# Last two gate slabs computed in turns, and key and query loads at other places of ScalarE's queue, in a streaming encoder step on one core

## The chip, the cores and the metric

The kernel runs on one core of one Trainium2 chip. The metric is the device time of one execution in microseconds (us); smaller is better. The five engines of the core run their own instruction streams and wait for each other on semaphores; TensorE's weight loads overlap its matmuls. DMA transfers are issued from the queues of SyncE and ScalarE.

## What is computed

One inference step of a two-layer encoder over 1074 token columns (1024 frames and 16 meta tokens of a new stream, 32 frames of a running one, two pads). Each layer, cut to what matters:

```python
h = rms_norm(x, gains[0])
z = h @ w_in            # q | k | v | indexer | conv B, C, x | gate A | gate B
# branch A: top-k sparse attention over the rotated keys
logits = einsum(q, k) * HEAD_DIM ** -0.5      # masked to the chosen keys
o = softmax(logits) @ v
y_a = o @ w_attn_out
y_b = (cb * conv(cc * cx)) @ w_conv_out
m = sigmoid(ga) * y_a + sigmoid(gb) * y_b
x += rms_norm(m @ w_o)
x += rms_norm(relu(rms_norm(x) @ w_up) ** 2 @ w_down)
```

All matrix products are in fp32 split in a high and a low part, three products each.

## The kernel before

Everything stands with the features on the 128 partitions and the 1074 columns in three pieces of 358. A weight slab is 1024 x 128: eight steps (index `k`) of nine matmuls (three products times three column pieces), 72 in all, which fill three PSUM banks. VectorE, ScalarE, GpSimd and SyncE work around it: SyncE loads the raw slab (`RAW`, L421, 512 KB), GpSimd splits it into its two parts (`W`, L447 and L449), TensorE multiplies (`slab_step`, L565), and ScalarE drains the banks.

The stage of this case lies in each layer between the input projection's last columns and the attention. Sixteen gate slabs (`S_GATE`) are computed in pairs `s` = 0 and 1, which have a weight buffer and a bank triple each (banks 3 to 5 and 0 to 2). ScalarE's `gate` waits for `slab_done`, drains the banks with a sigmoid into `GS` (L1253), and sends `GS` to HBM (L1256). The first fourteen run in a hardware loop, the last two are written out. GpSimd may overwrite a weight buffer when the slab that used it is done, and SyncE's load of the slab after next waits for that split.

The attention's operands lie in memory that the normed input `H` holds until then: `KS`, the keys, over the high part's steps 0 to 4, and the three buffers of `QS`, the queries of one row tile each, over steps 4 to 7. While the last slab runs, TensorE raises `half_h` when its steps 4 and 5 are done, and ScalarE then issues the loads from HBM: `k_load(0)` (the keys of the first row tile, 352 KB), `q_load(0)` (192 KB), `k_load(1)` (two transfers, 512 KB and 32 KB), later `q_load(1)` (512 KB), `k_load(2)` (the remaining keys, 1536 KB) and `q_load(2)` (512 KB). Row tiles come in the order `ORDER`: the short special tile (48 rows) is a = 0, then a = 1 to 8. `k_load(2)` is first needed at a = 3, `q_load(1)` and `k_load(1)` at a = 1, `q_load(2)` at a = 2.

In the attention, `logits` (L828) multiplies queries and keys for one head and one row tile, VectorE masks them and finds the smallest (`mask_row`, L1914), ScalarE takes the exponential (`exponent`, L1297), VectorE divides by the sum (`normalise`, L1923 and L1925), TensorE transposes (`turn_p`, L845), ScalarE copies the transposed tile (`PT`, L1029), and TensorE multiplies by the values (`values`, L857). TensorE's order is written out: for each step it takes the logits that `rows_at` names (two head groups ahead), then the transposes of the next step, then the values. VectorE waits for all stored gates at L1953. Each engine takes its instructions strictly in order. The attention begins on TensorE behind this wait, for both drained gate slabs:

```python
pe.wait_ge(gates_drained, (l + 1) * NGATE + 2)
```

Of the kernel before, what the change touches and what calls it, by code (L numbers as in the profile page):

```python
# [21 lines left out]
ALU, ACT, AX = mybir.AluOpType, mybir.ActivationFunctionType, mybir.AxisListType  # L22
# [9 lines left out]
KT = D_MODEL // P  # L32
# [18 lines left out]
NGATE, NCONV, NMERGE, NWO, NFB = 16, 12, 8, 8, 4  # L51
S_CONV, S_GATE = 0, NCONV
# [104 lines left out]
def build(nc, d):  # L157
    ctx = ExitStack()
    with ctx:
        names = set()  # L160

        def sem(name):
            assert name not in names
            names.add(name)
            return ctx.enter_context(nc.semaphore(name))
# [19 lines left out]
        def own(name, shape, dt):  # L185
            return at(name, shape, dt, region(size(shape, dt)))
# [53 lines left out]
        def prob(PA, i, g):  # L240

            return PA[:, i % 3 * GROUP + g, :] if i % 3 < 2 else PB[:, g, :]
# [42 lines left out]
        cst, _c = {}, 0  # L285
# [3 lines left out]
        SQRT = own("SQRT", [P, 1], F32)  # L289
# [18 lines left out]
        def bank(b, n=3):  # L308
            return PS[:, b:b + n, 0:CW]

        def ch(ap):

            return ap.rearrange("p (c n) -> p c n", c=NCH)
# [12 lines left out]
        slab_done = sem("slab_done")  # L326
# [18 lines left out]
        gates_drained, gates_stored = sem("gates_drained"), [sem("gates_stored0"), sem("gates_stored1")]  # L345
# [30 lines left out]
        half_h = sem("half_h")  # L376
# [9 lines left out]


        ENDS = [u + 1 for u, (_, _, kt) in enumerate(STEPS) if u + 1 == NU or STEPS[u + 1][2] == 0]

        def raw_q(l, k):  # L390
# [162 lines left out]
        def _(pe):  # L553
            def slab(l, i, s, b0, act, ks=range(KT), signal=True):

                ks = list(ks)
                for k in ks:
                    last = slab_step(s, b0, act, k, k == ks[0], k == ks[-1])
                last.then_inc(slab_done if signal else half_done, 1)

            def slab_step(s, b0, act, k, first, last):

                for w, a in ((0, 0), (0, 1), (1, 0)):
                    for c in range(NCH):
                        mm = nc.tensor.matmul(PS[:, b0 + c, 0:CW], W[:, s, w, k, :],  # L565
                                              act[:, a, k, c * CW:(c + 1) * CW],
                                              start=(first and w == 0 and a == 0), stop=(last and w == 1))
                return mm

            def item(w, bank_, j, c, act, ks, first, last):  # L570

                for k in ks:
                    for h, a in ((0, 0), (0, 1), (1, 0)):
                        mm = nc.tensor.matmul(PS[:, bank_, 0:CW], w[:, h, k, :], act[:, a, k, c * CW:(c + 1) * CW],  # L574
                                              start=(k == first and h == 0 and a == 0), stop=(k == last and h == 1))
                return mm
# [35 lines left out]
            def slab_in(l, i):  # L612
                pe.wait_ge(raw_split, l * NRAW + KT + i + 3)
# [33 lines left out]
            for l in range(DEPTH):  # L647
# [137 lines left out]
                with pe.Fori(0, NGATE // 2 - 1) as g:  # L785
                    for s in range(2):
# [1 line left out]
                        pe.wait_ge(conv_drained, l * 8 + 7 + s)  # L788
                        pe.wait_ge(gates_drained, l * NGATE + g * 2 + s + 1)
                        slab(l, g, s, 3 - 3 * s, H)  # L790
                for s in range(2):
                    slab_in(l, S_GATE + NGATE - 2 + s)
                    pe.wait_ge(gates_drained, (l + 1) * NGATE - 1 + s)
                    for k in range(KT):
                        last = slab_step(s, 3 - 3 * s, H, k, k == 0, k == KT - 1)
                        if s and k in (4, 5):
                            last.then_inc(half_h, 1)
                    last.then_inc(slab_done, 1)


                pe.wait_ge(gates_drained, (l + 1) * NGATE + 2)
# [87 lines left out]
                for k in range(KT):  # L889
                    pe.wait_ge(m_hi, l * NMERGE + k + 1)  # L890
                    pe.wait_ge(m_lo, l * NMERGE + k + 1)
                    for c in range(NCH):
                        last = item(W[:, 0], c, 0, c, H, [k], 0, KT - 1)
                        if k == KT - 1:
                            last.then_inc(item_done, 1)
                for n, (j, c) in enumerate(ITEMS):
# [5 lines left out]
                    last = item(WR[:, j - 1], n % 6, j, c, H, range(KT), 0, KT - 1)  # L902
# [68 lines left out]
                for s in range(2):  # L971
                    slab_in(l, S_MLP + 2 + s)
                    pe.wait_ge(up_drained, l * NFB * 8 + 2 + s + 1)
                    for k in range(KT):
                        if s == 0 and k == 4:
                            chunk_broadcast(l, 5)
                        last = slab_step(s, 3 * s, H, k, k == 0, k == KT - 1)
# [12 lines left out]
                for k in range(KT):  # L990
                    pe.wait_ge(a_hi, (l * NFB + NFB - 1) * 8 + k + 1)
                    pe.wait_ge(a_lo, (l * NFB + NFB - 1) * 8 + k + 3)
                    for i in range(NCH):
                        last = item(W[:, 0], i, 0, SIDES[i], A, [k], 0, KT - 1)
# [32 lines left out]
        def _(act):  # L1027
# [82 lines left out]
            for l in range(DEPTH):  # L1110
# [139 lines left out]
                def gate(g, s, rows):  # L1250
                    act.wait_ge(slab_done, l * NDONE + S_GATE + g * 2 + s + 1)
                    act.wait_ge(gates_stored[s], (l * 8 + g + 1) * 16)
                    nc.scalar.activation(ch(GS[:, s, :]), bank(3 - 3 * s), ACT.Sigmoid)\  # L1253
                        .then_inc(gates_drained, 1)
                    act.wait_ge(gates_drained, l * NGATE + g * 2 + s + 3)
                    act.dma_start(rows, GS[:, s, :]).then_inc(gates_stored[s], 16)  # L1256

                def q_load(a):
                    m = ROWS[ORDER[a]]
                    act.dma_start(QS[:, a % 3, :, 0:m].bitcast(F32), d["qs_keep"][ORDER[a], :, :, 0:m])\  # L1260
                        .then_inc(qs_in[a % 3], 16)

                def k_load(i):
                    cols = slice(KEY_PARTS[i][0], KEY_PARTS[i][1])
                    act.dma_start(KS[:, :, KEY0 + cols.start:KEY0 + cols.stop].bitcast(F32),
                                  d["ks_keep"][:, :, cols]).then_inc(ks_in[i], 16)
                    if i == 1:
                        act.dma_start(KS[:, :, 0:N_META].bitcast(F32),
                                      d["ks_keep"][:, :, META0:META0 + N_META]).then_inc(ks_in[i], 16)

                with act.Fori(0, NGATE // 2 - 1) as g:
                    for s in range(2):
                        gate(g, s, d["gates"][bass.ds(g * 2 + s, 1), :, :].rearrange("a p c -> p (a c)"))
                gate(NGATE // 2 - 1, 0, d["gates"][NGATE - 2])
                act.wait_ge(ks_stored, (l + 1) * 9 * 16)
                act.wait_ge(qs_stored, (l + 1) * 9 * 16)
                act.wait_ge(half_h, l * 2 + 1)
# [1 line left out]
                act.wait_ge(half_h, l * 2 + 2)  # L1279
                q_load(0)  # L1280
                k_load(1)
                gate(NGATE // 2 - 1, 1, d["gates"][NGATE - 1])
                q_load(1)
                k_load(2)
                q_load(2)

                def o_hi_copy(i):
                    a, kv = divmod(i, NKV)
# [4 lines left out]
                def exponent(i, g):  # L1293
                    t, c = ORDER[i // NKV], i % 3 * GROUP + g
                    m, row = ROWS[t], prob(PA, i, g)[0:ROWS[t], 0:EXT[t]]
                    act.wait_ge(masked, (l * NGRP + i) * GROUP + g + 1)
                    nc.scalar.activation(row, row, ACT.Exp, bias=LEAST[0:m, c:c + 1], scale=-1.0,  # L1297
                                         accum_out=DEN[0:m, c:c + 1]).then_inc(exp_done, 1)

                for g in range(GROUP):  # L1300
                    exponent(0, g)
                behind = [(1, g) for g in range(GROUP)]
                i = 0
                for u, (a, kv, kt) in enumerate(STEPS):
# [884 lines left out]
```

## Time and profile before

| | us |
|---|---|
| median of 3 runs | 3386.71 |
| lowest, highest | 3384.36, 3388.53 |
| the profiled execution's own time | 3384.59 |
| its span in the profile | 3382.8 |
| TensorE busy (of the span) | 3261.9 (96%) |
| VectorE, ScalarE, GpSimd busy | 1886.0, 772.9, 1125.0 |

The profile is of one execution. The span is the time from its first to its last instruction. TensorE is busy nearly all the time, so what the kernel can lose or gain at a place is what TensorE idles there. The granted share of TensorE's clock over the execution was 0.985.

### The profile page before, as it was taken

Reading aid. Unit: us, or ns where it says so; the run is one execution under the profiler, and the core shown is the slowest. Engines: PE = TensorE matmul, PEld = TensorE weight load, DVE = VectorE, ACT = ScalarE, POOL = GpSimd, SP = SyncE. Lnnn points to the kernel's source line nnn. Section 1 sums busy time; section 2 is a strip of 40 time slices with the busy share of each in tenths; the row PEclk is TensorE's granted clock in tenths of the full one; section 3 lists DMA queues with packets and bytes.
Section 4 is the critical chain, followed back from the end, with each engine's and each line's share of the span. In section 5 each row is a group of like instructions: output and inputs, shape, how many; then the busy total and the mean of one; then the engine's idle time right before and its main releaser. Section 6 shows DMA issues by size and latency. Waiting matters only on the chain.

```text
span 3382.8 us, 48630 instructions
## 1 busy us (share of the span) xinstructions
PE 3261.9 (96%) x19268; PEld 3105.5 (92%) x19268; DVE 1886.0 (56%) x3093; ACT 772.9 (23%) x1370; POOL 1125.0 (33%) x517
## 2 busy tenths in 40 slices
PE   5999999999999999999989999999999999999997
PEld 4989997679999999999979999966899999999997
DVE  6269997735562332415562899977346614233245
ACT  4330114731320100101244201156214201010011
POOL 2023332016343443434420333310263434343360
PEclk9999998999999999999989999989999999999998
DMA  3111223013311111111331112230232111111113
GB/s 132 59 59 49 76 89 114 19 65 113 114 55 44 44 44 44 49 44 44 107 112 57 59 44 88 91 101 13 99 111 94 56 44 44 44 44 44 46 60 105
DMA packets 97867, 230.02 MB, mean 68 GB/s; under 512 B 13024, under 2 KB 54592, under 8 KB 97728
## 3 DMA queue, kind: packets, MB, share of 16 engines
q1 hardware_dynamic: 36448, 126.50, 11.6%
q10 hardware_dynamic: 61280, 101.61, 8.7%
q8 instruction: 94, 1.54, 0.2%
q14 instruction: 45, 0.37, 0.0%
HBM read 176.44 MB, written 51.65 MB: 67 GB/s over the span
## 4 chain that ended last, share of the span: by engine, by line
PE 88%; DVE 5%; ACT 2%; issue 2%; DMA 2%; POOL 1%; ACTq 1%; SPq 0%; DVEq 0%; POOLq 0%
PE PS L565 62%; PE PS L574 8%; PE PS L667 5%; PE PS L857 5%; PE PS L828 3%; PE PS L845 2%; PE PS L737 1%; PE PS L699 1%; DVE X L1624 1%; DVE X L1630 1%; PE PS L681 1%; DVE HN L1579 1%; DMA HN<-in_xT 1%; DMA HN<-x_keep 1%; DVE H L1575 1%
## 5 line engine op out<-in xcount | busy, mean ns | idle before, releaser
L565 PE MATMUL PS<-H,W 128*128 128x358 f32 x8064 | 1329.8, 327 | 0.0
L565 PEld LDWEIGHTS PS<-H,W 128*128 128x128 f32 x8064 | 1327.6, 189 | 0.1
L447 POOL TENSOR_TENSOR W<-RAW,ones 128x1024 fp32r<-128x1024 f32 x184 | 358.7, 1949 | 1634.5 <-PE PS L565 1593.6
L565 PE MATMUL PS<-A,W 128*128 128x358 f32 x4608 | 760.1, 327 | 0.0
L565 PEld LDWEIGHTS PS<-A,W 128*128 128x128 f32 x4608 | 758.7, 189 | 1.5 <-issue 1.5
L449 POOL TENSOR_TENSOR W<-RAW,W 128x1024 fp32r<-128x1024 f32 x184 | 511.7, 2781 | 14.4
L1850 DVE TENSOR_SCALAR_CACHE_REDUCE PASS<-SC,TC,CST 128x400 bf16<-128x400 f32 x372 | 356.1, 1020 | 1.7
L667 PE MATMUL PS<-WQ,H 128*128 128x364 f32 (+1 forms) x1296 | 242.5, 343 | 24.4 <-ACT SB L1029 12.2
L2019 DVE TENSOR_TENSOR SQ<-SQ,RS 128x1074 f32<-128x1074 f32 x64 | 117.8, 1841 | 263.8 <-ACT SQ L1424 257.8
L1424 ACT ACTIVATE SQ<-PS 128x1074 f32<-128x1074 f32 x64 | 68.4, 1069 | 809.5 <-PE PS L565 806.6
L667 PEld LDWEIGHTS PS<-WQ,H 128*128 128x128 f32 (+1 forms) x1296 | 216.1, 188 | 36.8 <-ACT SB L1029 14.7
L2034 DVE TENSOR_TENSOR X<-X,PS 128x1074 f32 x32 | 40.8, 1274 | 306.6 <-PE PS L565 306.6
L2021 DVE TENSOR_TENSOR SQ<-SQ 128x1074 f32<-128x1074 f32 x64 | 205.8, 3216 | 2.2
L857 PE MATMUL PS<-PT,V 128*128 128x512 f32 (+3 forms) x368 | 193.5, 609 | 1.3 <-ACT PT L1029 1.3
L574 PE MATMUL PS<-A,WD 128*128 128x358 f32 x1008 | 168.0, 327 | 0.0
L574 PE MATMUL PS<-H,WR 128*128 128x358 f32 x1008 | 168.0, 326 | 0.0
L574 PEld LDWEIGHTS PS<-A,WD 128*128 128x128 f32 x1008 | 165.1, 188 | 0.0
L574 PEld LDWEIGHTS PS<-H,WR 128*128 128x128 f32 x1008 | 164.5, 188 | 0.0
L828 PEld LDWEIGHTS PS<-KS,QS 128*128 128x128 f32 (+1 forms) x480 | 83.4, 198 | 79.3 <-issue 51.0
L828 PE MATMUL PS<-KS,QS 128*128 128x512 f32 (+6 forms) x480 | 139.3, 412 | 11.6 <-DVE LEAST L1914 7.7
L1029 ACT ACTIVATE A<-SQ 128x1074 f32 (+1 forms) x64 | 70.6, 1103 | 341.7 <-DVE SQ L2021 341.7
L2024 DVE TENSOR_TENSOR A<-SQ,A 128x1074 f32 x64 | 83.3, 1302 | 97.9 <-ACT A L1029 97.9
(182 smaller groups left out, 2941.6 us busy)
## 6 DMA issues: line engine op xcount, KB each, us to landing
RAW<-in_w_slab SPq DMA_DIRECT2D x216, 512.0 KB, 3.5
gates<-GS ACTq DMA_DIRECT2D x32, 537.0 KB, 3.0
x_keep<-X ACTq DMA_DIRECT2D x9, 1432.0 KB, 7.6
GA<-gates ACTq DMA_DIRECT2D x16, 537.0 KB, 3.7
GB<-gates ACTq DMA_DIRECT2D x16, 537.0 KB, 4.6
ALO<-x_keep ACTq DMA_DIRECT2D x6, 1432.0 KB, 7.5
qs_keep<-QH ACTq DMA_DIRECT2D x16, 512.0 KB, 2.6
QS<-qs_keep ACTq DMA_DIRECT2D x16, 512.0 KB, 3.6
```

What stands on the lines that cost most here:

```text
L447: g_.tensor_tensor(hi, raw, one, ALU.mult).then_inc(hi_split, 1)
L449: g_.tensor_tensor(lo, raw, hi.bitcast(F32), ALU.subtract).then_inc(raw_split, 1)
L565: mm = nc.tensor.matmul(PS[:, b0 + c, 0:CW], W[:, s, w, k, :], act[:, a, k, c * CW:(c + 1) * CW], start=(first and w == 0 and a == 0), sto ...
L574: mm = nc.tensor.matmul(PS[:, bank_, 0:CW], w[:, h, k, :], act[:, a, k, c * CW:(c + 1) * CW], start=(k == first and h == 0 and a == 0), st ...
L667: last = nc.tensor.matmul(PS[0:m, b, 0:QG], H[:, a, k, t * P:t * P + m], WQ[:, k, w, b * QG:(b + 1) * QG], start=(k == 0 and w == 0 and a ...
L828: last = nc.tensor.matmul(flat[0:m, c0 + dst:c0 + dst + w], QS[:, a % 3, GROUP * kv + q, 0:m], KS[:, 2 * kv + x, key:key + w], start=(x == ...
L857: nc.tensor.matmul(PS[:, 6 + kv, 0:GROUP * m], V[0:w, vt, :], PT[0:w, u % 3, 0:GROUP * m], start=(kt == 0), stop=(kt == len(key_tiles(t)) ...
L1029: return nc.scalar.activation(out, in_, ACT.Copy)
L1850: did(V_.tensor_scalar(PASS[0:m, SC_OFF[t]:SC_OFF[t] + EXT[t]], row(t), at_least, cst["negk"][0:m, c:c + 1], op, ALU.add, accum_out=CNT[0: ...
L2019: V_.tensor_tensor(SQ[:, s, :], SQ[:, s, :], RS[:, :], ALU.mult).then_inc(up_scaled, 1)
L2021: V_.tensor_tensor(SQ[:, s, :], SQ[:, s, :], SQ[:, s, :], ALU.mult).then_inc(up_sq, 1)
L2024: V_.tensor_tensor(A[:, 1, jj, :].rearrange("p a n -> p (a n)"), SQ[:, s, :], A[:, 0, jj, :].bitcast(F32).rearrange("p a n -> p (a n)"), A ...
```

## The change

In TensorE's stream the last two gate slabs are computed in turns: steps 0 to 5 of slab 0, steps 0 to 5 of slab 1, steps 6 and 7 of slab 0, steps 6 and 7 of slab 1. `half_h` is still raised at steps 4 and 5 of slab 1. In ScalarE's stream the drain of gate slab 0 moves behind `k_load(1)`, `k_load(2)` moves from behind the last gate to between the two last gates, `q_load(2)` moves behind the first four exponentials, and one exponential of a single column into a tile that nothing reads stands behind `q_load(1)`. All of it happens once in each layer.

```diff
-                for s in range(2):
-                    slab_in(l, S_GATE + NGATE - 2 + s)
-                    pe.wait_ge(gates_drained, (l + 1) * NGATE - 1 + s)
-                    for k in range(KT):
-                        last = slab_step(s, 3 - 3 * s, H, k, k == 0, k == KT - 1)
-                        if s and k in (4, 5):
-                            last.then_inc(half_h, 1)
-                    last.then_inc(slab_done, 1)
+                for ks in (range(6), range(6, KT)):
+                    for s in range(2):
+                        if 0 in ks:
+                            slab_in(l, S_GATE + NGATE - 2 + s)
+                            pe.wait_ge(gates_drained, (l + 1) * NGATE - 1 + s)
+                        for k in ks:
+                            last = slab_step(s, 3 - 3 * s, H, k, k == 0, k == KT - 1)
+                            if s and k in (4, 5):
+                                last.then_inc(half_h, 1)
+                        if KT - 1 in ks:
+                            last.then_inc(slab_done, 1)
...
-                gate(NGATE // 2 - 1, 0, d["gates"][NGATE - 2])
                 act.wait_ge(ks_stored, (l + 1) * 9 * 16)
                 act.wait_ge(qs_stored, (l + 1) * 9 * 16)
                 act.wait_ge(half_h, l * 2 + 1)
...
                 act.wait_ge(half_h, l * 2 + 2)
                 q_load(0)
                 k_load(1)
+                gate(NGATE // 2 - 1, 0, d["gates"][NGATE - 2])
+                k_load(2)
                 gate(NGATE // 2 - 1, 1, d["gates"][NGATE - 1])
                 q_load(1)
-                k_load(2)
-                q_load(2)
+                nc.scalar.activation(SQRT[:, :], cst["ident"][:, 0:1], ACT.Exp)
...
                 for g in range(GROUP):
                     exponent(0, g)
+                q_load(2)
```

The order on ScalarE, first layer, before: from the drain of gate slab 0 to the second four exponentials. `GS_65` is the gate buffer, `KS_72` and `QS_73` the keys and queries, `PA_74` the probabilities.

```order
L1253 ACTIVATE GS_65<-PS 128x1074 [waits gates_stored0,slab_done]
L1256 DMA gates<-GS_65 128x1074 [waits gates_drained]
L1265 DMA KS_72<-ks_keep 128x4x176 [waits half_h,qs_stored,ks_stored]
L1260 DMA QS_73<-qs_keep 128x8x48 [waits half_h]
L1265 DMA KS_72<-ks_keep 128x4x256
L1268 DMA KS_72<-ks_keep 128x4x16
L1253 ACTIVATE GS_65<-PS 128x1074 [waits gates_stored1,slab_done]
L1256 DMA gates<-GS_65 128x1074 [waits gates_drained]
L1260 DMA QS_73<-qs_keep 128x1024
L1265 DMA KS_72<-ks_keep 128x4x768
L1260 DMA QS_73<-qs_keep 128x1024
L1297 ACT_TABLE_LOAD
```

The same stretch of ScalarE in the changed kernel, whose line numbers are three higher.

```order
L1268 DMA KS_72<-ks_keep 128x4x176 [waits half_h,qs_stored,ks_stored]
L1263 DMA QS_73<-qs_keep 128x8x48 [waits half_h]
L1268 DMA KS_72<-ks_keep 128x4x256
L1271 DMA KS_72<-ks_keep 128x4x16
L1256 ACTIVATE GS_65<-PS 128x1074 [waits gates_stored0,slab_done]
L1259 DMA gates<-GS_65 128x1074 [waits gates_drained]
L1268 DMA KS_72<-ks_keep 128x4x768
L1256 ACTIVATE GS_65<-PS 128x1074 [waits gates_stored1,slab_done]
L1259 DMA gates<-GS_65 128x1074 [waits gates_drained]
L1263 DMA QS_73<-qs_keep 128x1024
L1288 ACT_TABLE_LOAD
L1288 ACTIVATE SQRT<-CST 128x1
```

Three loads now stand ahead of the drain of slab 0. The load of the remaining keys (128x4x768) stands ahead of the last gate's store and of `q_load(1)` (the first 128x1024), where it stood behind both. The table load no longer has the second 128x1024 load ahead of it.

On TensorE the last two slabs read alike in both orders, since the turns change only which weights a matmul takes. What waits there for the loads, before and in the changed kernel alike, is the stream of the first attention steps, shown from before. The first row is the first logits, the third the first of row tile a = 1.

```order
L828 MATMUL PS<-KS_72,QS_73 48x176 [waits ks_in0,past_in,qs_in0,v_put,gates_drained]
...
L845 MATMUL PS<-CST,PA_74 48x48 [waits p_ready] x4
L828 MATMUL PS<-KS_72,QS_73 128x144 [waits masked,qs_in1,ks_in1]
L828 MATMUL PS<-KS_72,QS_73 128x144
L845 MATMUL PS<-CST,PA_74 128x48 x4
L857 MATMUL PS<-PT,V 128x192 [waits pt_made]
```

Nothing of this moved; `qs_in1` is the landing of `q_load(1)`, and what stands behind the third row on TensorE waits with it.

## Rows read from the trace of the kernel before

**Rows 1.** Timeline of TensorE, first layer: start, duration, group, idle before.

```profile
516.80 26.84 PE L565 MATMUL PS<-H,W 128*128 128x358 f32 x162
545.29 0.49 PE L828 MATMUL PS<-KS,QS 128*48 128x176 f32 x4 [1.65 <-DMA QS<-qs_keep]
...
551.98 0.70 PE L828 MATMUL PS<-KS,QS 128*128 128x144 f32 x2
```

**Rows 2.** Timeline of ScalarE, same stretch; ACTq rows are its DMA issues.

```profile
531.84 1.07 ACT L1253 ACTIVATE GS<-PS 128x1074 f32<-128x1074 f32 x1 [10.78 <-PE PS L565]
...
539.32 0.60 ACTq L1265 DMA_DIRECT2D KS<-ks_keep  x1
...
542.01 0.86 ACTq L1268 DMA_DIRECT2D KS<-ks_keep  x1
543.68 1.07 ACT L1253 ACTIVATE GS<-PS 128x1074 f32<-128x1074 f32 x1 [10.77 <-PE PS L565]
544.78 0.36 ACTq L1256 DMA_DIRECT2D gates<-GS  x1
545.18 0.44 ACTq L1260 DMA_DIRECT2D QS<-qs_keep  x1
545.65 0.90 ACTq L1265 DMA_DIRECT2D KS<-ks_keep  x1
546.58 0.75 ACTq L1260 DMA_DIRECT2D QS<-qs_keep  x1
547.36 1.28 ACT L1297 ACT_TABLE_LOAD   x1 [2.61 <-issue]
548.65 0.44 ACT L1297 ACTIVATE PA<-PA,LEAST 48x176 f32<-48x176 f32 x1
```

**Rows 3.** Timeline of VectorE and of GpSimd, same stretch.

```profile
546.08 0.08 DVE L1914 DVE_READ_ACCUMULATOR2_ANT LEAST<- 48x1 f32 x1
...
543.79 1.90 POOL L447 TENSOR_TENSOR W<-RAW,ones 128x1024 fp32r<-128x1024 f32 x1 [4.82 <-PE PS L565]
545.77 2.35 POOL L449 TENSOR_TENSOR W<-RAW,W 128x1024 fp32r<-128x1024 f32 x1
```

**Rows 4.** DMA issues of 539.2 to 546.5 us: size, time to landing.

```profile
KS<-ks_keep ACTq DMA_DIRECT2D x1, 1536.0 KB, 11.0
gates<-GS ACTq DMA_DIRECT2D x1, 537.0 KB, 4.9
RAW<-in_w_slab SPq DMA_DIRECT2D x1, 512.0 KB, 3.6
QS<-qs_keep ACTq DMA_DIRECT2D x1, 512.0 KB, 5.9
KS<-ks_keep ACTq DMA_DIRECT2D x1, 32.0 KB, 4.8
```

**Rows 5.** DMA issues of 546.57 to 547.3 us, then of 558 to 558.4 us.

```profile
QS<-qs_keep ACTq DMA_DIRECT2D x1, 512.0 KB, 11.3
...
QS<-qs_keep ACTq DMA_DIRECT2D x1, 512.0 KB, 3.6
```

**Rows 6.** Second layer: timelines of TensorE and ScalarE, then its DMA issue of `q_load(1)`.

```profile
2224.68 0.70 PE L828 MATMUL PS<-KS,QS 128*128 128x144 f32 x2
...
2216.39 1.07 ACT L1253 ACTIVATE GS<-PS 128x1074 f32<-128x1074 f32 x1 [10.78 <-PE PS L565]
2217.89 0.45 ACTq L1260 DMA_DIRECT2D QS<-qs_keep  x1
...
QS<-qs_keep ACTq DMA_DIRECT2D x1, 512.0 KB, 4.9
```

**Rows 7.** Windows: busy time by engine, granted clock, DMA share, GB/s.

```profile
546.80:557.90 11.10, 8.81 (x41) 6.09 (x39) 6.68 (x42) 7.25 (x28) 1.32 (x1) 0.50 0.90 305
...
546.30:563.50 17.20, 14.91 (x63) 11.05 (x64) 10.46 (x63) 9.81 (x39) 1.82 (x1) 0.50 0.72 240
```

**Rows 8.** The tile SQRT: duration ns min/median/max of its instructions.

```profile
L1392 ACT ACTIVATE SQRT<-CST x2: 203/204/205, 825.4 to 2498.2; 128x1 f32<-128x1 f32 x2
```

## The prediction

> **What bounds the kernel now.** I read the timeline of TensorE around the end of the gate slabs first. The last slab's matmuls end at 543.64 us (516.80 + 26.84); then TensorE idles 1.65 us and begins the first logits at 545.29, the idle time ended by the landing of the first queries [rows 1]. From there it works in short bursts, each behind a mask or a division of VectorE, until the logits of row tile a = 1, `logits(2, 0)`, begin at 551.98 [rows 1]. So the stage between is a hand-over of 8.34 us in which TensorE does little, once in each layer; in the second it is 8.32 us (the last gate's drain at 2216.39 is as far behind its slab's end as the first layer's 543.68, so that slab ends at 2216.36, and the same logits start at 2224.68) [rows 1, 2, 6].
>
> Then I read ScalarE in the same stretch, to see what the short bursts wait for. The last gate is drained from 543.68 to 544.75, its store, three loads and a table load follow one by one, and the first exponential starts at 548.65, the moment the table is loaded [rows 2]. Its input was ready far earlier: VectorE had the first minimum at 546.16 (546.08 + 0.08) [rows 3]. From 546.16 to 548.65 the hand-over therefore hangs on ScalarE's queue and not on the masks. What follows (division, transposes) hangs on the exponentials up to 551.98.
>
> Last I read the transfers, since the change reorders them. An issue's start plus its time to landing gives the landing: the small key load of 32 KB (issue 542.01) at 546.8, the last gate's store at 549.7, `q_load(1)` at 551.1, `k_load(2)` at 556.7, and `q_load(2)` at 557.9 [rows 2, 4, 5]. They land in the order of issue. A load as large as `q_load(2)` needs 3.6 us alone and needed 11.3 us behind `k_load(2)` [rows 5]. The reader is to see that ScalarE's transfers form a line that is served in order and is full here, and that `q_load(1)` landed only 0.9 us before TensorE asked for it at 551.98.
>
> **The change, part by part.** All sums are against the profiled execution's own 3384.59 us, which is 2.12 us below the median of the runs shown.
>
> *The turns.* A slab takes 11.84 us (543.68 - 531.84) [rows 2], a step 1.48. The matmuls are the same 144 in number and shape and both slabs' weights are split by then, so TensorE ends at 543.64 as before: 0. (Slab 1 begins two steps earlier than it did, at 528.8; a split takes 4.3 us [rows 3] from the release of the buffer two slab lengths before the end, 520.0, so 4 us of cover remain.) `half_h` rises five and four steps ahead of the end in place of three and two: 2.96 us earlier, at 536.24 and 537.72. Slab 0 is done at 540.68 and not at 531.80.
>
> *First logits.* `q_load(0)` landed at about 545.2; with its issue 2.96 us earlier it lands near 542.3, and the wait that ends last is then the drain of the last gate, 544.75. First logits at 544.8: 0.49 us earlier. This is not a gain by itself, because ScalarE is later than the first mask in either order.
>
> *The first exponential.* Behind the last gate's store stand `q_load(1)` (ends 545.62), then the table load, 1.28 us, then the one-column exponential, for which the nearest row is the one-column activation at 0.20 us [rows 2, 8]. First real exponential: 545.65 + 1.28 + 0.20 + 0.03 = 547.16, where it was 548.65: 1.49 us earlier. `k_load(2)` (0.90 us of issue) and `q_load(2)` (0.75) have left this path, the table load has not. `k_load(2)`'s issue now lies between slab 0's drain and slab 1's: 540.7 + 1.07 + 0.36 + 0.90 and the gaps ends at 543.1, before 543.68, so it is covered by 0.5 us. `q_load(2)`'s issue lies behind the fourth exponential, where ScalarE waits for transposes anyway: 0. All later waits of the hand-over hang on the exponentials, so TensorE asks for `q_load(1)` 1.49 us earlier, at 550.49. If it is there, that is the gain, in each layer.
>
> *When `q_load(1)` lands.* Here is the term that decides. In the new order the line is: `k_load(0)`, `q_load(0)`, `k_load(1)`, slab 0's store, `k_load(2)`, slab 1's store, `q_load(1)`. Slab 0's store used to be over before the line began, and `k_load(2)` used to be behind. The rate of the full line: from the landing of the 32 KB load (546.8) to that of `q_load(2)` (557.9) there went the gate store, `q_load(1)`, `k_load(2)`, `q_load(2)` and one raw slab (SyncE's, let go by the split that ends at 548.1): 537 + 512 + 1536 + 512 + 512 = 3609 KB in 11.1 us, 325 KB/us [rows 2 to 5]. The window over this stretch says 305 GB/s, or 298 KB/us; from the store's landing to the end, 3072 KB in 8.2 us, it is 375 [rows 4, 5, 7]. I take 325, and 298 and 375 as bounds.
>
> The 32 KB load was issued at 542.0 and landed at 546.8. In the new order its issue is 2.96 us earlier; it would land at 543.8, or sooner, because the raw slab (landed in 3.6 us [rows 4]) that ran beside the line at its start does not come at this time any more: its split now waits for slab 0's end at 540.68 and 4.3 us of GpSimd, so it is issued at about 545.1, into the middle of the line. I take 543.5, bounds 542.2 (543.8 less the raw slab's 512 KB at 325 KB/us) and 543.8. Behind it, up to `q_load(1)`: 537 + 1536 + 512 (the raw slab) + 537 + 512 = 3634 KB, at 325 KB/us 11.2 us: 554.7. That is 2.7 us after TensorE's 551.98. Low bound 542.2 + 3634/375 = 551.9, no loss and no gain. High bound: a second raw slab, whose split ends near 549.3, also goes first: 543.8 + 4146/298 = 557.7, a loss of 5.7 us.
>
> In the second layer `q_load(1)` landed at 2222.8, which is 6.4 us after its slab's end, where the first layer had 7.4 [rows 1, 2, 4, 6]. Half of that difference as my estimate for the longer line: loss 2.2 us.
>
> Where the stall goes: TensorE takes its stream in order, so behind `logits(2, 0)` the transposes and values that are ready wait as well, and VectorE has `mask_row(2, 0)` ahead of the divisions of the second head group. ScalarE's copies and exponentials get ahead, but TensorE was busy from 551.98 on without a gap of note, so nothing makes the delay good. `k_load(2)` landing earlier gives nothing: it is first needed at a = 3.
>
> Sum: +2.7 + 2.2 = +4.9 us, 3389.5 on the profiled execution's scale, 3391.6 on that of the median. I predict **3391.5 us**. The 1.49 us is not added, as a wait for the later thing swallows it.
>
> *A rule weighed against the rows.* The landings of [rows 2, 4, 5] are in the order of issue. The Trainium skill ("DMA: Bandwidth & Descriptors", Queues, rings and completion order) says that on each of the 16 engines descriptors are consumed in ring order, and that completion across engines is not bound to be in order. By the first half `q_load(1)` cannot pass `k_load(2)`, which speaks against this change and gives the sum above; the trace agrees, with 11.3 us against 3.6 for equal loads. If the second half were large here, `q_load(1)` could finish on time and the sum would be that of the first rival.
>
> **The rivals.** *Faster: `q_load(1)` is there in time.* All loads start 2.96 us earlier, and if the line had run dry before `k_load(2)`, or the loads shared the engines, `q_load(1)` would land no later than before. For it: the low bounds above end at 551.9. Against it: the line was served in order and at full rate. At 551.1 (as before) the first layer gains 0.9 us and the second 1.49; with both in time 2 x 1.49 = 3.0. That gives 3383.7 to 3384.4 on the median's scale. The point that decides is a landing of `q_load(1)` before 550.5. The Trainium skill ("ScalarE: Activation LUTs", What ACT_TABLE_LOAD costs) adds a drain of 1.38 us to a table load; the row shows the exponential 1.29 us after the load's start, so there is none behind it, and if one came the gain would be nearly gone. Chance 0.13.
>
> *Much slower: the stall is at the high bound and the clock stays low.* In the 17.2 us from 546.3 the granted clock is 0.50, the lower level of 1.2 GHz, after TensorE had idled at the hand-over, and it did 14.91 us of work in them [rows 7]. Another 3 us of idling could keep it there for as much longer; work then runs at half pace, 1.5 us lost. With both raw slabs ahead of `q_load(1)`: 5.7 + 1.5 in the first layer and 0.5 less in the second, +13.9 at most; I price the case at half of the way from the forecast, +9.4: 3396.1. It decides when the landing is later than 555.5. Chance 0.17.
>
> *No change: the two cancel.* If the landing falls between 551.0 and 552.7 in both layers, the time is within 1.5 us of before: 3386.7. That is the low bounds' case. Chance 0.12.
>
> **How the numbers follow.** Forecast (+2 to +7.5 us) 0.58, faster 0.13, no change 0.12, much slower 0.17. 0.2% of this kernel is 6.8 us, about what a measurement of it can tell from no change. The gain cannot reach it by any mechanism that I see (3.0 us at most): faster 0.04 for what I do not see. Slower by over 6.8 us: nearly all of the much slower case and a tenth of the forecast's: 0.22. The rest, 0.74, is within. The range reaches from 3384.5 (part of the gain) to 3397 (the much slower case's price and a little more). The likeliest case's own range is 3388.5 to 3394.
>
> **What would show it.** In the changed trace: `half_h`'s first load at 5 steps before the slabs' end; first exponential some 3.5 us after that end where it was 5.0; the landing of `q_load(1)` about 11 us after the end where it was 7.4 and 6.4; TensorE idle for some 4 us before the first logits of 128x144, ended by the queries' DMA; `q_load(1)`'s time to landing near 9.5 us where it was 5.9 and 4.9. I am wrong if those logits start earlier than 8.3 us after the slabs' end, if the engines serve `q_load(1)` beside `k_load(2)`, or if the time moves in a stage away from this hand-over.

## The result and the profile after

| | us |
|---|---|
| before, median of 11 runs beside the changed kernel | 3384.68 (3381.09 to 3388.53) |
| changed, median of 11 runs | 3393.53 (3392.35 to 3396.59) |
| ratio, 95% interval | 1.0026 (1.0017 to 1.0036) |
| predicted | 3391.5 (3384.5 to 3397) |

The changed kernel is 8.85 us slower. That is inside the range that was given and on the side that was forecast, but 0.26%, beyond the 0.2% within which I had held the time more likely. The rise is also larger than the +2 to +7.5 us of the likeliest case. The predicted time was counted from 3386.71, the median of the three runs that were known; eleven runs put before at 3384.68. The measured rise of 8.85 us, counted from the first median, would be 3395.6.

TensorE in the first layer of the changed kernel, from the timeline (start, duration, group, idle before), beside [rows 1]. The gate slabs end at 543.23 us.

```profile
516.69 26.54 PE L565 MATMUL PS<-H,W 128*128 128x358 f32 x160
544.38 0.53 PE L831 MATMUL PS<-KS,QS 128*48 128x176 f32 x4 [1.15 <-ACT GS L1256]
...
551.11 0.27 PE L848 MATMUL PS<-CST,PA 48*48 48x48 f32 x1 [0.40 <-DVE PA L1929]
556.77 0.68 PE L831 MATMUL PS<-KS,QS 128*128 128x144 f32 x2 [5.39 <-issue]
```

The first logits start 1.15 us after the slabs' end where it was 1.65, and the logits of row tile a = 1 start 13.5 us after it where it was 8.3. TensorE idles 5.39 us there. The releaser reads "issue", because the wait is on a DMA's semaphore whose landing is a little older than the start; the DMA rows settle it.

ScalarE in the same stretch, beside [rows 2].

```profile
535.91 0.60 ACTq L1268 DMA_DIRECT2D KS<-ks_keep  x1
...
538.60 0.65 ACTq L1271 DMA_DIRECT2D KS<-ks_keep  x1
540.28 1.07 ACT L1256 ACTIVATE GS<-PS 128x1074 f32<-128x1074 f32 x1 [19.67 <-PE PS L565]
...
541.77 0.53 ACTq L1268 DMA_DIRECT2D KS<-ks_keep  x1
543.26 1.06 ACT L1256 ACTIVATE GS<-PS 128x1074 f32<-128x1074 f32 x1 [1.92 <-PE PS L565]
544.36 0.35 ACTq L1259 DMA_DIRECT2D gates<-GS  x1
544.75 0.46 ACTq L1263 DMA_DIRECT2D QS<-qs_keep  x1
545.24 1.28 ACT L1288 ACT_TABLE_LOAD   x1 [0.91 <-ACT GS L1256]
546.53 0.20 ACT L1288 ACTIVATE SQRT<-CST 128x1 f32<-128x1 f32 x1
546.57 0.33 ACTq L1263 DMA_DIRECT2D QS<-qs_keep  x1
546.64 0.42 ACT L1300 ACTIVATE PA<-PA,LEAST 48x176 f32<-48x176 f32 x1
```

The first exponential starts 3.4 us after the slabs' end (5.0 before). `q_load(1)` is issued at 544.75. The last gate's store and it, in the DMA issues of 544.7 to 544.79 us (size, time to landing), beside [rows 4]:

```profile
gates<-GS ACTq DMA_DIRECT2D x1, 537.0 KB, 10.3
QS<-qs_keep ACTq DMA_DIRECT2D x1, 512.0 KB, 11.9
```

544.75 + 11.9 = 556.7, and TensorE starts at 556.77. The load took 5.9 us before.

VectorE and GpSimd in the hand-over of the changed kernel, beside [rows 3]:

```profile
547.38 1.66 DVE L1929 TENSOR_SCALAR PA<-PA,RDEN 48x176 f32<-48x176 f32 x1
...
549.41 0.30 DVE L1929 TENSOR_SCALAR PA<-PA,RDEN 48x176 f32<-48x176 f32 x1
...
544.62 1.89 POOL L447 TENSOR_TENSOR W<-RAW,ones 128x1024 fp32r<-128x1024 f32 x1
546.59 2.34 POOL L449 TENSOR_TENSOR W<-RAW,W 128x1024 fp32r<-128x1024 f32 x1
```

The first division takes 1.66 us, a later one of the same shape 0.30. It began beside the second of GpSimd's instructions, which ends at 548.93 (546.59 + 2.34), and ended 0.1 us behind it, at 549.04.

All kernels of this study are compared by times after the slabs' end (the start of the last gate's drain less 0.04 us): when `q_load(1)` landed, when the logits of 128x144 started, and when the first gates are loaded for the merge (`GA<-gates`), which is the attention's end. First and second layer:

| kernel | `q_load(1)` landed | logits 128x144 | attention's end | time, us | ratio to before (95%) |
|---|---|---|---|---|---|
| before | 7.4, 6.5 | 8.3, 8.3 | 181.3, 181.2 | | |
| changed | 13.5, 13.1 | 13.5, 13.2 | 185.9, 185.5 | 3393.5 | 1.0026 (1.0017 to 1.0036) |
| e1 | 8.0, 8.0 | 8.1, 8.1 | 181.0, 181.0 | 3383.7 | 0.9997 (0.9988 to 1.0006) |
| e2 | 12.9, 11.3 | 13.0, 11.4 | 185.6, 184.3 | 3392.0 | 1.0021 (1.0012 to 1.0031) |
| e3 | 7.3, 6.6 | 7.4, 6.8 | 180.3, 178.7 | 3382.2 | 0.9992 (0.9983 to 1.0001) |
| e4 | 10.9, 10.3 | 11.0, 10.4 | 189.4, 188.7 | 3401.3 | 1.0050 (1.0036 to 1.0063) |
| e5 | 10.9, 10.6 | 11.0, 10.7 | 182.9, 182.6 | 3389.5 | 1.0014 (1.0005 to 1.0023) |
| e6 | 6.3, 6.1 | 6.7, 6.7 | 178.7, 178.7 | 3382.0 | 0.9992 (0.9982 to 1.0001) |
| e7 | 6.2, 6.2 | 6.7, 6.7 | 178.7, 178.7 | 3382.9 | 0.9994 (0.9985 to 1.0003) |
| e8 | 8.1, 8.0 | 8.4, 8.4 | 181.0, 181.3 | 3385.6 | 1.0003 (0.9994 to 1.0012) |
| e9 | 6.0, 6.1 | 6.7, 6.7 | 179.0, 177.6 | 3378.5 | 0.9985 (0.9976 to 0.9995) |
| e10 | 9.5, 9.0 | 9.6, 9.1 | 181.9, 183.6 | 3386.7 | 1.0004 (0.9995 to 1.0013) |
| e11 | 7.5, 6.9 | 8.3, 8.3 | 181.0, 180.0 | 3381.9 | 0.9992 (0.9983 to 1.0001) |

Each kernel was run 11 times, e4 5 times. Two executions far outside the rest (13511.5 us of before, beside e9 to e11, and 9377.8 us of e11) are left out of the ratios. Before ran again beside each group: 3385.2 us median beside e1 to e4, 3384.4 beside e5 to e8, 3384.0 beside e9 to e11. The attention's end moved by 4.6 and 4.3 us in the changed kernel, 8.9 in all, which is the whole loss. The attention's end is from one profiled execution of each kernel, the time the median of all.

### The profile page after: what moved, and what is told of

Its sections match the earlier page's. It is cut to its first block, busy times and chain, and to the rows that moved or that the text cites. A ratio compares the mean times of both kernels' runs of the same rounds, so it can differ in the third digit from the quotient of the medians.

```text
span 3393.0 us, 48632 instructions
## 1 busy us (share of the span) xinstructions
PE 3261.9 (96%) x19268; PEld 3105.1 (92%) x19268; DVE 1880.9 (55%) x3093; ACT 773.1 (23%) x1372; POOL 1118.6 (33%) x517
## 3 DMA queue, kind: packets, MB, share of 16 engines
q1 hardware_dynamic: 36448, 126.50, 11.3%
## 4 chain that ended last, share of the span: by engine, by line
PE 88%; DVE 5%; ACT 2%; issue 2%; DMA 2%; POOL 1%; ACTq 0%; SPq 0%; DVEq 0%; POOLq 0%
PE PS L565 62%; PE PS L574 8%; PE PS L667 5%; PE PS L860 5%; PE PS L831 2%; PE PS L848 2%; PE PS L737 1%; PE PS L699 1%; DVE X L1628 1%; DVE X L1634 1%; PE PS L681 1%; DVE HN L1583 1%; DMA HN<-in_xT 1%; DMA HN<-x_keep 1%; DVE H L1579 1%
## 5 line engine op out<-in xcount | busy, mean ns | idle before, releaser
L831 PE MATMUL PS<-KS,QS 128*128 128x512 f32 (+6 forms) x480 | 138.5, 408 | 22.2 <-issue 10.4
```

The costliest lines, as they stand in the source:

```text
L831: last = nc.tensor.matmul(flat[0:m, c0 + dst:c0 + dst + w], QS[:, a % 3, GROUP * kv + q, 0:m], KS[:, 2 * kv + x, key:key + w], start=(x == ...
```

## The experiments

**e1: `k_load(2)` behind `q_load(1)`.** The changed kernel, with one load moved:

```diff
                 gate(NGATE // 2 - 1, 0, d["gates"][NGATE - 2])
-                k_load(2)
                 gate(NGATE // 2 - 1, 1, d["gates"][NGATE - 1])
                 q_load(1)
                 nc.scalar.activation(SQRT[:, :], cst["ident"][:, 0:1], ACT.Exp)
+                k_load(2)
```

> The changed kernel with k_load(2) issued behind q_load(1) and the table load instead of between the last two gates; turns and table preload stay. Theory (the order of the line): q_load(1) lands 7 us after the slabs' end or sooner (13.5 in the changed kernel), the first logits of 128x144 start about 7.0 us after the end (8.3 before, 13.5 changed), and the time is 2 to 3 us below before. Rival (the turns, which push two raw slabs into the line, make it late): q_load(1) still lands 10 us or more after the end, and at least half of the loss of 8.9 us stays.

The loss is gone, with turns and table load in place. So without the early place of this one load there is no loss; e2 shows how much it makes by itself. But the gain of 2 to 3 us did not show: the logits came at 8.1 and not at 7.0. Two things were late together there: `q_load(1)` landed at 8.0 with one raw slab beside it in the line, and the first division took 1.67 us, as in the changed kernel, so that TensorE could not have asked before about 8 us either.

**e2: only `k_load(2)` moved.** The kernel before, with no turns and no early table load:

```diff
                 k_load(1)
+                k_load(2)
                 gate(NGATE // 2 - 1, 1, d["gates"][NGATE - 1])
                 q_load(1)
-                k_load(2)
                 q_load(2)
```

> The kernel before with one edit: k_load(2) stands ahead of the last gate, between k_load(1) and it; no turns, no preload. Theory (order of the line): from the landing of the 32 KB load, 3.2 us after the slabs' end, 1536 + 537 + 512 KB at 310 KB/us go ahead of the queries, landing 11.5 us after the end, logits of 128x144 3.2 us later than before in each layer, time +5 to +6 us. Rival (turns and raw slabs make the loss): within 2 us of before.

The loss appears without the rest of the change: +6.8 us, the queries landing 12.9 and 11.3 us after the end. TensorE in its first layer (timeline) shows the same hole as in the changed kernel:

```profile
550.04 0.27 PE L845 MATMUL PS<-CST,PA 48*48 48x48 f32 x1 [0.40 <-DVE PA L1925]
556.08 0.67 PE L828 MATMUL PS<-KS,QS 128*128 128x144 f32 x2 [5.77 <-issue]
```

e1 and e2 together settle the cause from both sides: the early `k_load(2)` alone makes 6.8 of the 8.85 us. The other 2 us go with the second raw slab, which the turns put into the line, but the intervals of the two kernels overlap, so this part is not shown by the times. The expectation had 11.5 us for the landing in both layers and left out the one raw slab of this kernel; that slab landed ahead of the queries in the first layer (555.2 against 556.0) and behind them in the second (2231.8 against 2231.3), which goes with 12.9 and 11.3 us.

**e3: only the early table load.** The kernel before, with `k_load(2)` and `q_load(2)` behind the table load:

```diff
                 q_load(1)
+                nc.scalar.activation(SQRT[:, :], cst["ident"][:, 0:1], ACT.Exp)
                 k_load(2)
-                q_load(2)
...
                 for g in range(GROUP):
                     exponent(0, g)
+                q_load(2)
```

> The kernel before with the table load right behind q_load(1) and k_load(2) and q_load(2) behind it; no turns, slab 0's gate at its old place. Theory: first exponential 1.5 us earlier; q_load(1) lands where it did (7.4 and 6.4 us after the end), so the first layer gains 0.9 and the second 1.5 us: time 2 to 2.5 us below before. Rival (the hand-over hangs on something else, the masks or the clock): within 0.7 us of before.

The logits come at 7.4 and 6.8, and each time `q_load(1)` had landed 0.1 and 0.2 us before. This is the gain of 0.9 and 1.5 us that the sum gave for queries in time. The time fell by 3.0 us by the medians, but the ratio's interval just reaches 1, so the gain is shown by the rows and not by the time alone.

**e4: the raw slabs held back.** The changed kernel; GpSimd, and SyncE behind it, wait for `q_load(1)`:

```diff
-                split_slabs(2, S_WO // 2)
+                split_slabs(2, S_MERGE // 2)
+                g_.wait_ge(qs_in[1], (l * 3 + 1) * 16)
+                split_slabs(S_MERGE // 2, S_WO // 2)
```

> The changed kernel, but GpSimd splits the first two merge slabs only when q_load(1) has landed, so that SyncE's two raw slabs come behind it. Theory (the raw slabs are the part of the line that my sum had as one and not two): q_load(1) lands 1024 KB / 310 = 3.3 us earlier, about 10.2 us after the slabs' end, and the time falls 5 to 6 us below the changed kernel's. Rival (raw slabs run beside ScalarE's line at no cost): q_load(1) within 0.7 us of 13.5, time as the changed kernel.

The landing moved as the line says, from 13.5 and 13.1 to 10.9 and 10.3. The time did the opposite: 7.7 us above the changed kernel's. The expectation missed that the splits would now fall on VectorE's divisions. VectorE and GpSimd in the first layer (timeline):

```profile
555.82 1.10 DVE L1931 TENSOR_SCALAR PA<-PA,RDEN 48x176 f32<-48x176 f32 x1
...
557.02 2.32 DVE L1931 TENSOR_SCALAR PA<-PA,RDEN 48x176 f32<-48x176 f32 x1
...
559.45 1.75 DVE L1931 TENSOR_SCALAR PA<-PA,RDEN 48x176 f32<-48x176 f32 x1
...
561.30 2.31 DVE L1931 TENSOR_SCALAR PA<-PA,RDEN 48x176 f32<-48x176 f32 x1
...
554.92 1.90 POOL L447 TENSOR_TENSOR W<-RAW,ones 128x1024 fp32r<-128x1024 f32 x1 [30.14 <-DMA QS<-qs_keep]
556.89 2.35 POOL L449 TENSOR_TENSOR W<-RAW,W 128x1024 fp32r<-128x1024 f32 x1
559.20 1.90 POOL L447 TENSOR_TENSOR W<-RAW,ones 128x1024 fp32r<-128x1024 f32 x1
561.17 2.34 POOL L449 TENSOR_TENSOR W<-RAW,W 128x1024 fp32r<-128x1024 f32 x1
```

Four divisions of 0.30 us take 7.5 us in all, each waiting for one of the four GpSimd instructions to end; TensorE idles 6.11 us for the mask that stands behind them on VectorE.

**e5, e6, e7: the splits late.** They tell the two effects of the raw slabs apart. Each replaces the one call by

```diff
+                split_slabs(2, S_MERGE // 2)
+                g_.wait_ge(pv_done, l * NU + ENDS[15] + 2)
+                split_slabs(S_MERGE // 2, S_WO // 2)
```

e5 in the changed kernel, e6 in e1, e7 in e3.

> The changed kernel, but GpSimd splits the first two merge slabs only late in the attention (two value steps into the last row tile), so neither their raw loads nor their splits fall into the hand-over. Theory (late queries cost what they are late, and the extra loss of the run before came from VectorE's divisions of 2.3 us in place of 0.3 beside the splits): q_load(1) lands 10.9 and 10.3 us after the slabs' end as there, all divisions of 48x176 take 0.3 us, and the time is 4 to 5 us above before, some 4 below the changed kernel. Rival (splits that come late hold up the merge): the time stays at the changed kernel's or above, with TensorE idle before the first merge slab.

> The changed kernel with k_load(2) behind q_load(1), and the splits of the first two merge slabs late in the attention. Theory: with no raw slab in the line q_load(1) lands 6 us after the slabs' end, the first division takes 0.3 us and not 1.67, the logits of 128x144 start 6.8 us after the end (8.1 with the splits at their place), time 3 us below before. Rival (the divisions are slow for another reason): 8.1 us after the end again, time within 1 us of the run without the late splits.

> The kernel before with the early table load and no turns, and the splits of the first two merge slabs late in the attention. Theory: q_load(1), which ended last there at 7.4 and 6.6 us, lands about 1.3 us earlier without the raw slab that ran ahead of the line, logits of 128x144 at 6.8 us after the end in both layers, time 3 to 4 us below before. Rival (the turns are needed for it): 7.4 us and no more gain than the early table load alone.

In e5 the queries land nearly as in e4 (10.9 and 10.6), all first divisions take 0.30 us, and the time is 3389.5: +5.0 us. The logits are 2.7 + 2.3 = 5.0 us later than before, the attention's end 1.6 + 1.4 = 3.0; where the 1.0 us in each layer is won back is seen under e9 and e11. In e6 and e7 the logits come at 6.7 in both layers, 1.6 us before their place in the kernel before, with `q_load(1)` landed 0.4 to 0.6 us ahead of them; the hand-over no longer hangs on a transfer. e6's queries and division in the first layer, whose slabs end at 546.27 (timelines of VectorE and TensorE):

```profile
550.41 0.30 DVE L1931 TENSOR_SCALAR PA<-PA,RDEN 48x176 f32<-48x176 f32 x1
...
552.99 0.70 PE L833 MATMUL PS<-KS,QS 128*128 128x144 f32 x2
```

The attention ends 2.6 us earlier per layer in both. The medians gave only 2.4 and 1.6 us of those 5.2; where the rest went is not settled by these runs, and their intervals (down to 0.9982 and 0.9985) allow it. A cost of the late splits in the merge is not seen: from the attention's end to the next gate slabs' end and from the second attention's end to the end of the program, the profiled executions take 2476.0 to 2477.7 us in all with late splits (e5, e6, e7, e9) and 2474.8 to 2479.3 without. Nor is the part ahead of the first hand-over steady: its slabs end at 543.1 to 543.8 us in most of these executions, at 546.3 in e6's and at 545.7 in e8's. That e6 and e7 agree says that the turns give nothing once the raw slabs are out of the way.

**e8: only the turns.**

```diff
                 gate(NGATE // 2 - 1, 0, d["gates"][NGATE - 2])
-                k_load(2)
                 gate(NGATE // 2 - 1, 1, d["gates"][NGATE - 1])
                 q_load(1)
-                nc.scalar.activation(SQRT[:, :], cst["ident"][:, 0:1], ACT.Exp)
+                k_load(2)
+                q_load(2)
```

(and `q_load(2)` no longer behind the exponentials)

> The changed kernel's turns, with ScalarE's queue behind them as before (both gates, q_load(1), k_load(2), q_load(2), table load at the first exponential). Theory: the turns by themselves give nothing: first exponential 5.0 us after the slabs' end, q_load(1) lands at 8, logits of 128x144 at 8.3 to 8.5, time within 1.5 us of before. Rival (the turns are what costs): 3 us or more above before.

As the theory says: 1.0003, logits at 8.4. Loads that start 3 us earlier land `q_load(1)` 0.7 and 1.5 us later than before, since slab 0's store and a raw slab have moved into the line.

**e9 and e11: unread matmuls in TensorE's waits**, on e6 and on the kernel before. They test the price of the clock, whose granted share is 1.00 (the level of 2.4 GHz) or 0.50 (1.2 GHz).

```diff
+                for _ in range(5):
+                    nc.tensor.matmul(PS[:, 7, 0:512], identr[:, :], IQ[:, :, :].rearrange("p h n -> p (h n)"),
+                                     start=True, stop=True)
                 pe.wait_ge(gates_drained, (l + 1) * NGATE + 2)
```

Further ones stand between the first eight logits and in the first transposes.

> The version with k_load(2) behind q_load(1) and late splits, plus 17 to 18 matmuls in each layer whose result is never read (identity times IQ, 512 or 256 columns, into bank 7) in TensorE's waits of the hand-over. Theory (the half clock after the hand-over costs time, because TensorE bounds the steps behind it): the granted clock stays at 1.00 or falls for less than the 13.7 us, the attention ends 175 to 176 us after the slabs' end (178.7 without), time 5 to 6 us below that version, 3376. Rival (VectorE bounds those steps, so the clock is free of cost there): 178.7 again and the same time; or slower by what the fillers delay.

> The kernel before with the same unread matmuls in TensorE's waits, nothing else. Theory (half clock costs): q_load(1) and the exponentials where they were, logits of 128x144 8.3 us after the slabs' end, clock at 1.00 or shortly low, the attention ends 2 to 3 us earlier than 181.3, time 4 to 6 us below before. Rival (VectorE bounds): no change.

The clock still fell to 0.50 after the hand-over, but later and for less: in e9 from 9.5 and 11.1 us after the slabs' end and for 10.2 and 6.8 us (e6: from 4.9 and 5.2, 13.7 us each), in e11 from 9.4 and 9.5 for 10.2 us (before: from 2.7 and 2.6, 17.1 us). The attention's end moved by +0.3 and -1.1 us in e9 and by -0.2 and -1.2 in e11, where 2.7 to 3.7 and 2 to 3 us were expected. So this first low stretch costs little; the expectation overrated it.

A second low stretch, some 30 us after the slabs' end, does cost, and the expectations did not look at it. It lasts 3.4 us in both layers of before and e1, in the first of e3 and e11 and in the second of e2 and e8, 6.8 us in the second of e10, and is absent from all other layers. In e3, one and the same kernel, the 10 us from 28 us after the slabs' end read, first and second layer (windows, columns as in [rows 7]):

```profile
571.21:581.21 10.00, 10.00 (x38) 6.06 (x37) 7.19 (x26) 7.19 (x21) 0.00 (x0) 0.83 0.01 2
2243.53:2253.53 10.00, 9.59 (x44) 5.94 (x44) 8.61 (x32) 7.75 (x22) 0.00 (x0) 1.00 0.00 0
```

TensorE is busy all of the first row and gets fewer matmuls done in it (38 for 44). ScalarE's copies of transposed tiles (`PT`) count the steps: from the ninth to the thirteenth copy 8.5 us pass in every layer of these 13 kernels that lacks the second low stretch, 9.4 in each with 3.4 us of it, and 11.1 in the one with 6.8; from the fifteenth to the 88th copy all of them take 131.4 to 131.5 us. So the second low stretch of 3.4 us costs 1.0 us, and its absence is the 1.0 us in each layer by which e5, e6 and e7 do better at the attention's end than at the logits (172.9 us between the two in before, 171.9 to 172.0 in these three). Of the -1.2 us of e11's second layer it is 1.0 too. The first stretch, by contrast, is 17.1 us in e1's first layer and 13.7 in its second, and from the first to the ninth copy both take 20.1 us. Its late part is not quite free: in e8's first layer it begins later and ends 21.9 us after the slabs' end (19.1 in the second), and these copies take 20.7 us for 20.1. Why the second stretch comes in some layers and not in others, no run here was made to tell.

e9's time, 3378.5, is below before with an interval that leaves out 1, and it is the fastest kernel of this study. Its distance to e6 is within the intervals of both.

**e10: half of the load ahead.** The changed kernel with `k_load(2)` in two transfers of 768 KB:

```diff
-                k_load(2)
+                k_half(0)
                 gate(NGATE // 2 - 1, 1, d["gates"][NGATE - 1])
                 q_load(1)
                 nc.scalar.activation(SQRT[:, :], cst["ident"][:, 0:1], ACT.Exp)
+                k_half(1)
```

> The changed kernel with k_load(2) cut in two transfers of 768 KB, one at its changed place ahead of the last gate, one behind q_load(1) and the table load. Theory (the line is served in order at 310 KB/us, so the delay goes by the KB ahead): q_load(1) lands 2.5 us earlier, 11.0 and 10.6 us after the slabs' end, and the time is 4 to 5 us below the changed kernel's. Rival (any large load ahead brings the raw slabs in, and the size matters little): within 0.7 us of 13.5 and 13.1.

The delay goes by what is ahead, but more strongly than expected: the landing is 4.0 and 4.1 us earlier, not 2.5. At 310 KB/us that is 1240 KB, the 768 of the half load and most of a raw slab: the second raw slab was issued at 549.1 in both kernels, and landed at 556.2 ahead of `q_load(1)` (556.7) in the changed one and at 555.9, behind it (552.7), here. Time 6.8 us below the changed kernel's. That the attention ends at 183.6 us in the second layer and at 181.9 in the first, though its logits come earlier, goes with the second low stretch of 6.8 us there.

## Why the prediction was right, and where it was off

*The turns cost nothing on TensorE.* Right: the drain of slab 0 starts two steps before slab 1's (540.28 and 543.26), and e8 is level with before.

*First logits 0.49 us earlier.* Right: 1.15 us after the slabs' end for 1.65, released by the gate's drain.

*The first exponential 1.49 us earlier.* Right: 3.42 after the end for 5.01, 1.6 us. The one-column exponential took the 0.20 us of its row, and followed the table load's start by 1.29 us, so no further wait came behind the load. `q_load(2)`'s issue did not wait for the fourth exponential, as the step had it; it came ahead of the first, at no cost.

*TensorE asks for `q_load(1)` 1.49 us earlier.* Wrong in the changed kernel: its last transposes before the question begin at 551.11, and in the kernel before the logits followed such a start by 0.2 us, so the question would come 8.1 us after the slabs' end and not 6.9. The step took all that follows the exponentials as unchanged, while the turns had moved a GpSimd split onto the first division. The division took 1.4 us longer there, hidden under the late queries; in e1 it alone would have kept the logits at about 8 us, as the queries would have. The same step holds where no split is near: 6.7 in e6 and e7.

*When `q_load(1)` lands.* This term decided, as the prediction said, and it was mis-sized: 11.1 and about 10.5 us after the end were forecast, 13.5 and 13.1 measured. The start of the line was right (the 32 KB load landed at 542.9). The sum behind it was short by one item: the second raw slab, which I had left to the high bound, landed at 556.2, ahead of the queries. 3634 + 512 = 4146 KB in the 13.7 us from 542.9 to 556.7 are 302 KB/us, at the low end of the rates that I had, 298 and 325. Of the 2.4 us in the first layer the second slab is 1.6 (512 KB at 325 KB/us) and the rate 1.0, less 0.2 for the earlier start. e4 and e5, with both raw slabs out of the line, landed at 10.3 to 10.9.

*The sum.* Forecast 2.7 + 2.2 = 4.9 us of later logits, measured 5.2 + 4.9 = 10.1. That the stall is not made good later was nearly right: of 10.1 us the attention's end shows 8.9, and the time 8.85. The step that was wrong is thus the size of the stall: it was twice the forecast, and the rise of 8.85 us lies outside the likeliest case's +2 to +7.5. That the time, 3393.5, still lies inside that case's 3388.5 to 3394 is luck, since the range was laid from a median of before that eleven runs put 2.0 us lower. The whole range would have held it without luck, because the second raw slab was in the high bound and priced in the slower rival.

*The rule on ring order.* The row bears out its first half: `q_load(1)` never landed before a load ahead of it on ScalarE's queue. Its second half, completion out of order, shows in no row of that queue. The two queues together are another matter: a raw slab issued from SyncE's queue at 544.83 landed at 552.7, 2.0 us ahead of the last gate's store, which ScalarE's queue had issued before it at 544.36. The line is in order only within one queue.

*The rivals.* Queries in time: refuted by the changed kernel's rows, and true of e3, e6 and e7, where the 1.6 us is gained. Much slower, chance 0.17: by its own sign, a landing later than 555.5 or 11.9 us after the slabs' end, this was the real case, and the forecast's one raw slab was not. Its clock part was not of weight. The first low stretch did last longer, 23.9 us from 545.8 in the first layer:

```profile
545.70:569.70 24.00, 15.96 (x63) 11.21 (x64) 13.01 (x67) 10.76 (x43) 3.16 (x2) 0.50 0.47 177
```

(a window of the changed kernel, columns as in [rows 7]). But e9 and e11 price that stretch low, and from the logits of 128x144 to the ninth copy of `PT` the changed kernel takes 20.5 us in both layers for 20.2 in before, 0.3 us more. The stretch is 20.5 us in the second layer, where before had 17.1. Neither layer has the second low stretch of 3.4 us; from the logits to the attention's end the changed kernel takes 172.4 and 172.3 us for 172.9 in both. That is the 1.2 us between 10.1 and 8.9.

## What to carry to other kernels

Before moving a transfer ahead of others in one engine's queue, list everything that is served between the first of them and the one that is waited for first, the other queues' transfers too, with the time at which each is issued under the new order; a load that is needed first belongs first, however idle the slot looks. Loads that start earlier are worth nothing where the same edit lets other traffic into the same stretch, as in e8. Early work on an engine that is otherwise idle (GpSimd's splits) has to be placed by what runs on its neighbour at that time: of the three places tried here, the end of the attention was the best by the attention's end.

## What the runs showed of the hardware that I had not expected

VectorE's SBUF-to-SBUF divisions wait for whole instructions of GpSimd's splits: 0.30 us alone, 1.10 to 2.32 us beside a split, ending 0.1 us behind one of its instructions. The splits themselves took the same 1.9 and 2.3 us beside masks and beside divisions. The masks beside the same splits, which read their first operand from PSUM, kept their 0.33 us. The Trainium skill ("SBUF — State Buffer", the entry on the shared port pair) says that the loser blocks fully and does not share the bandwidth; the trace agrees.

ScalarE's queue starts a DMA ahead of arithmetic that stands before it: `q_load(2)` is written behind four exponentials and was issued at 546.57, before the first of them began at 546.64; in the second layer it was 2222.88 against 2222.95. So that each engine takes its instructions strictly in order, as is said at the start, does not hold for the start of a DMA issue against the start of arithmetic on ScalarE.

The same half clock has a price that depends on the place: 6.9 us less of it right after the hand-over moved the attention's end by 0.2 us (e11, first layer), and 3.4 us of it 30 us after the slabs' end, where TensorE is busy without a gap, cost 1.0 us (e3's two layers).
